# Reordering the first products, the end of the HGRN stage and the start of the S5 stage in a hybrid decoder step

**Profile.** One profiled execution on the slowest core, in us unless ns is written; L12 is line 12 of the kernel. 1 busy time (PEld: TensorE's weight loads), 2 busy tenths in 40 slices (PEclk: granted clock), 3 DMA queues, 4 the chain that ended last, 5 costly groups with the idle time before them and its releaser, 6 DMA issues.

```text
span 2280.1 us, 43576 instructions
## 1 busy us (share of the span) xinstructions
PE 2248.5 (99%) x18152; PEld 2217.3 (97%) x18152; DVE 1210.3 (53%) x1708; ACT 679.8 (30%) x836; POOL 2.2 (0%) x15
## 2 busy tenths in 40 slices
PE   9999999999999899999999999999989999999998
PEld 9999999999999799999999999999989999999998
DVE  5767775467778754433344674234367444423343
ACT  5222222344545332211223322122333332212223
POOL 0000000000000000000000000000000000000000
PEclk9999999999999999999999999999999999999999
DMA  4324543333232053223413323232374232223312
GB/s 136 92 81 119 144 122 95 95 93 94 77 90 63 29 146 106 76 77 108 109 55 94 92 74 85 84 90 69 103 227 149 82 91 76 78 76 90 89 58 76
DMA packets 401465, 215.97 MB, mean 95 GB/s; under 512 B 30849, under 2 KB 394578, under 8 KB 401362
## 3 DMA queue, kind: packets, MB, share of 16 engines
q1 hardware_dynamic: 388834, 201.44, 31.8%
q10 hardware_dynamic: 12528, 13.08, 1.7%
HBM read 195.37 MB, written 23.30 MB: 96 GB/s over the span
## 4 chain that ended last, share of the span: by engine, by line
PE 93%; DVE 4%; ACT 1%; DMA 1%; issue 1%; SPq 0%; DVEq 0%; ACTq 0%
PE ps L2033 87%; PE ps L2212 2%; PE ps L1996 1%; DVE w_lo L1183 1%; DMA wb<-wb_d 1%; PE ps L2402 0%; PE ps L2290 0%; DVE o_rs L1764 0%; DMA w_raw<-in_ffn_w_in_dram 0%; PE ps L2377 0%; PE ps L2391 0%; PE ps L2254 0%; PE ps L2263 0%; PE ps L2281 0%; PE ps L2272 0%
## 5 line engine op out<-in xcount | busy, mean ns | idle before, releaser
L2033 PE MATMUL ps<-h_hi,w_hi 128*128 128x288 f32 x3328 | 720.9, 298 | 2.6 <-DVE t_a L1209 2.0
L2033 PE MATMUL ps<-h_hi,w_lo 128*128 128x288 f32 x3328 | 712.1, 296 | 0.0
L2033 PE MATMUL ps<-h_lo,w_hi 128*128 128x288 f32 x3328 | 711.7, 295 | 0.0
L2033 PEld LDWEIGHTS ps<-h_hi,w_hi 128*128 128x128 f32 x3328 | 534.8, 189 | 13.0 <-issue 6.0
L2033 PEld LDWEIGHTS ps<-h_hi,w_lo 128*128 128x128 f32 x3328 | 535.6, 189 | 0.0
L2033 PEld LDWEIGHTS ps<-h_lo,w_hi 128*128 128x128 f32 x3328 | 535.5, 189 | 0.0
L1183 DVE TENSOR_TENSOR w_lo<-w_raw,w_hi 128x2048 fp32r<-128x2048 f32 (+3 forms) x183 | 366.9, 2005 | 131.1 <-ACT w_hi L746 129.4
L746 ACT ACTIVATE w_hi<-w_raw 128x2048 fp32r<-128x2048 f32 (+3 forms) x183 | 307.1, 1678 | 245.9 <-PE ps L2033 236.0
L2033 PE MATMUL ps<-g_hi,w_hi 128*128 128x288 f32 x1408 | 302.0, 296 | 0.0
L2033 PE MATMUL ps<-g_hi,w_lo 128*128 128x288 f32 x1408 | 301.5, 295 | 0.0
L2033 PE MATMUL ps<-g_lo,w_hi 128*128 128x288 f32 x1408 | 301.5, 295 | 0.0
(11 more groups left out here) (367 smaller groups left out, 1669.9 us busy)
## 6 DMA issues: line engine op xcount, KB each, us to landing
w_raw<-in_ffn_w_in_dram SPq DMA_DIRECT2D x176, 512.0 KB, 4.9
w_raw<-in_ffn_w_out_dram SPq DMA_DIRECT2D x64, 384.0 KB, 4.1
w_raw<-in_ffn_w_out_dram SPq DMA_DIRECT2D x64, 320.0 KB, 3.6
w_raw<-in_hgrn_w_in_dram SPq DMA_DIRECT2D x32, 512.0 KB, 5.4
w_raw<-in_s_w_glu_dram SPq DMA_DIRECT2D x16, 512.0 KB, 5.1
wc_d<-c_pow ACTq DMA_DIRECT2D x8, 512.0 KB, 3.4
wb_d<-wb_st ACTq DMA_DIRECT2D x8, 512.0 KB, 4.2
s_in<-in_state_hgrn_dram SPq DMA_DIRECT2D x8, 512.0 KB, 4.9
```

The lines of the kernel that those rows point to most:

```text
L2033: ins = M.matmul(ps[:, 2 * b + h, 0:HALF], w[j][:, at:at + P], v[:, k, h * HALF:(h + 1) * HALF], start=k == 0 and n == 0, stop=k == ph.kt ...
```

**Starting point.**

- time, median of 3 runs (lowest, highest): 2281.86 us (2279.24, 2284.0)
- time of the profiled execution: 2281.86 us
- span of the profiled execution: 2280.1 us
- TensorE matmuls busy: 2248.5 us (99%)
- TensorE weight loads busy: 2217.3 us (97%)
- VectorE busy: 1210.3 us (53%)
- ScalarE busy: 679.8 us (30%)
- granted TensorE clock over the span: 0.997
- TensorE's share of the chain that ended last: 93%

**Task.**

```python
def _trunk(x, ...):
    for i in range(DEPTH):                       # DEPTH = 2
        x = x + 0.5 * _swiglu(_rmsnorm(x, ln_ffn1[i]), ffn1_w_in[i], ffn1_w_out[i])
        h = _rmsnorm(x, ln_mix[i])
        if i % 2 == 0:
            out, s_T = _hgrn2_mixer(h, st_hgrn[j], lbs[i], hgrn_w_in[j], hgrn_gnorm[j], hgrn_w_out[j])
        else:
            out, sr, si = _s5_mixer(h, st_re[j], st_im[j], ...)
        x = x + out
        x = x + 0.5 * _swiglu(_rmsnorm(x, ln_ffn2[i]), ffn2_w_in[i], ffn2_w_out[i])
    return _rmsnorm(x, ln_final), new states

def _swiglu(h, w_in, w_out):
    a, b = jnp.split(h @ w_in, 2, axis=-1)
    return (jax.nn.silu(a) * b) @ w_out

def _hgrn2_mixer(h, s0, lb, w_in, gnorm, w_out):     # 8 heads of 128
    q, f, i, g = jnp.split(h @ w_in, 4, axis=-1)
    fg = lb + (1 - lb) * sigmoid(f);  k = (1 - lb) * sigmoid(-f)
    o, s_T = scan:  S_t = diag(fg_t) S_(t-1) + k_t v_t^T,  o_t = S_t^T q_t
    o = o * rsqrt(mean(o * o) + EPS) * gnorm
    return (o * silu(g)) @ w_out, s_T

def _s5_mixer(h, s0_re, s0_im, ...):                 # 64 groups, 64 complex states each
    s_t = lam_bar * s_(t-1) + b_bar u_t;  y = Re(c s_t) + d * u
    a, gate = jnp.split(gelu(y) @ w_glu, 2, axis=-1)
    return a * sigmoid(gate), last states
```

**Patch.** In the start, ScalarE makes `h_hi` of tiles 0 and 1 and then both halves of the first weight split; VectorE copies tokens 2 and 3 earlier and makes `h_lo` of tile 1 after tokens 3; TensorE does both column tiles of input tile 0, then of tile 1, and so on. In the last HGRN step that has a head (n is None), ScalarE splits the output weights before the hold of level 2, and VectorE makes their `w_lo` after the third pair of levels instead of before it; its reciprocal quarter 1 comes after the fourth pair of levels and quarter 2 before the chain of states. In the S5 stage VectorE computes the decay of the sampled states (`sampled_decay`) before the reciprocal of the norm instead of after the scaling of the first two lifted tiles, without the `settle` (bookkeeping of the program) at its end.

```diff
--- before.py
+++ after.py
@@ -799,16 +799,16 @@
                 nc.scalar.activation(sq_rows[0:n, c, :], x_rows[0:n, c, :], ACT.Square,
                                      accum_out=rows_rs[0:n, c:c + 1]).then_inc(rows_sq, 1)
 
-            def first_split(a, done):
+            def first_split():
 
                 act.wait_ge(w_dma[0], 32)
-                at = slice(a * UNIT // 2, (a + 1) * UNIT // 2)
-                nc.scalar.activation(w_hi[0][:, at], w_raw[0][:, at], ACT.Copy).then_inc(done, 1)
-
-            norm_tile(0, 0, (x_read, 1))
-            first_split(0, first_high)
-            norm_tile(0, 1, (x_read, 2))
-            first_split(1, w_hi_done[0])
+                for a, done in enumerate((first_high, w_hi_done[0])):
+                    at = slice(a * UNIT // 2, (a + 1) * UNIT // 2)
+                    nc.scalar.activation(w_hi[0][:, at], w_raw[0][:, at], ACT.Copy).then_inc(done, 1)
+
+            for m in range(2):
+                norm_tile(0, m, (x_read, m + 1))
+            first_split()
             for m in range(2, NK):
                 norm_tile(0, m, (x_read, m + 1))
                 if 2 < m < 5:
@@ -1026,10 +1026,10 @@
                             root(READS[(ph.kind, ph.name)])
                         else:
                             split(ph, 1, n, ph, n - 1)
+                    elif m is not None:
+                        split(PH[n_ph + 1], 1, 0, ph, None)
                     if m is not None:
                         hold(m, 1 - b, 2)
-                        if n is None:
-                            split(PH[n_ph + 1], 1, 0, ph, None)
                         hold(m, 1 - b, 4)
                     if n is not None and not last:
                         project_f(n, b)
@@ -1225,11 +1225,13 @@
             take_tokens(0)
             take_tokens(1)
             norm_tile(0, 0)
+            take_tokens(2)
             first_rest(0, first_high, first_low)
+            take_tokens(3)
             norm_tile(0, 1)
-            take_tokens(2)
             first_rest(1, w_hi_done[0], w_ready[0])
-            for m in range(3, NK):
+            norm_tile(0, 2)
+            for m in range(4, NK):
                 take_tokens(m)
                 norm_tile(0, m - 1)
             norm_tile(0, NK - 1)
@@ -1794,18 +1796,16 @@
                         if not isinstance(n, int) or n:
                             dve.wait_ge(silu_g, n)
                         take(pre[:], 1, n, 0)
-                    if n is None and m is not None:
-                        rest(PH[n_ph + 1], 1, 0)
                     if m is not None:
                         levels(m, mb, 2)
                     if last:
                         dve.wait_ge(silu_g, n)
                         take(pre[:], 1, n, 0)
+                    if n is None and m is not None:
+                        rest(PH[n_ph + 1], 1, 0)
                     if n is not None and not last:
                         gates(n, b)
                     invert(before, 0)
-                    if n is None:
-                        invert(before, 1)
                     if m is not None:
                         levels(m, mb, 3)
                     if n is not None and not last:
@@ -1817,14 +1817,11 @@
                     if last:
                         gates(n, b)
                         rest(PH[n_ph + 1], 0, 0)
-                    if last:
+                    if n is None or last:
                         invert(before, 1)
-                    if n is not None:
-                        invert(before, 2)
+                    invert(before, 2)
                     if m is not None:
                         chain(m, mb, turn)
-                    if n is None:
-                        invert(before, 2)
                     invert(before, 3)
                     normalise(before)
                     o_rest(before)
@@ -1872,9 +1869,9 @@
                     link.begin(V.tensor_tensor(sampled, s5_in[:], by[0], ALU.mult))
                     link(V.tensor_tensor(crossed[:, ::-1], s5_in[:], by[1], ALU.mult))
                     link(V.tensor_tensor(sampled, sampled, crossed, ALU.add))
-                    link.settle()
 
                 dve.wait_ge(ssq_done, 4 * NK)
+                sampled_decay()
                 dve.wait_ge(sd_done, 5)
                 V.reciprocal(rs8[:], rs8[:]).then_inc(rstd_done, 1)
                 dve.wait_ge(rstd_done, 4)
@@ -1944,7 +1941,6 @@
                 for b in range(2):
                     V.memset(s5_s[b][:, :, :, 0:1], 0.0)
                 scale_lifted(1)
-                sampled_decay()
                 for ct in range(NK):
                     states(ct)
                 z_rest(NK - 2)
@@ -2062,19 +2058,12 @@
                 tokens(m)
             keep_busy(2)
             pe.wait_ge(vec_done, 1)
-            def first_steps(a, m):
-
-                product(PH[0], 0, a, 0, h_hi, h_lo, lambda k: pe.wait_ge(h_ready, k + 1), (m, m + 1))
-
-            first_steps(0, 0)
-            first_steps(0, 1)
-            pe.wait_ge(x_rest_in, 16)
-            tokens(NK // 2)
             for m in range(NK):
-                if m > 1:
-                    first_steps(0, m)
-                first_steps(1, m)
-                if 0 < m < NK // 2:
+                for a in range(2):
+                    product(PH[0], 0, a, 0, h_hi, h_lo, lambda k: pe.wait_ge(h_ready, k + 1), (m, m + 1))
+                if m == 0:
+                    pe.wait_ge(x_rest_in, 16)
+                if m < NK // 2:
                     tokens(NK // 2 + m)
             pe.wait_ge(x_read, NK)
```

**Estimate beforehand.** TensorE, busy 2248.5 of 2280.1 us, was taken to bound the kernel, so added waits would hardly be taken back. Start 1.9, HGRN end 3.9 and S5 1.1 sum to 6.9, giving about 2288.6 us, range 2284.8 to 2291.5.

**Outcome.** Slower: a run takes 0.52% more time than it did.

The changed kernel takes 2293.39 us (median of 8 runs, 2288.39 to 2304.82) against 2281.74 us before (8 runs, 2279.24 to 2286.56): ratio 1.0052, 95% interval 1.0034 to 1.0070. It is slower, by 11.65 us in the medians, and lies above the range of the prediction. The profiled execution took 2292.08 us, with a span of 2290.3 us against 2280.1, so the two traces can account for 10.2 us.

What follows compares the result with a forecast made beforehand.

Steps and rivals of the forecast that it cites:

- The forecast waits of the start: Kernel start: first product about 0.4 us later, then TensorE waits 1.6 for the w_lo half; together +1.9.
- The hold behind the output weight split: End of the HGRN stage: ScalarE's hold of level 2 stands behind the split, so TensorE starts the levels 2.0 us later.
- The moved w_lo of the output product: End of the HGRN stage: w_lo ready at about 769.5, where TensorE wants it at 767.1: +2.4 us.
- the strongest way to a time that is not slower: VectorE reaches output w_lo early enough, later waits take back the start: some 3.5 us remain, 2285.4; within 0.2% 0.14.
- The reciprocal quarter ahead of the chain of states: End of the HGRN stage: moving a reciprocal quarter ahead of the chain gives about 0.5 us back.
- The S5 part: S5 start: sampled decay waits for s_in and delays the reciprocal, which gates u_lift and the first block products: +1.1 us.
- the 2 us which VectorE saves behind it: S5: the 2 us VectorE saves later are time in which it waited for TensorE anyway.
- The failed step: Sum over the three reordered places, 1.9 + 3.9 + 1.1 = 6.9 us, with no term for the clock.

**Why the direction was right and the size too small.**

The change makes the kernel slower because TensorE, busy 99% of the span, waits longer in four places, and because its clock falls to half behind two of them. Of the 10.2 us between the two profiled executions the new waits cost 7.7 net (2.0 at the start, 1.95 and 2.7 at the end of the HGRN stage with 0.5 given back, 1.57 at the start of S5) and the low clock 3.0 (1.5 twice); small shifts elsewhere (-0.6 up to 750 us, +0.9 up to 1680, -0.8 after 1684, most of it shorter waits for a weight DMA) make the rest. Of the parts put into the old kernel one at a time, the reordered end of the HGRN stage cost most (ratio 1.0020, interval 1.0006 to 1.0035), the start and the S5 part 1.0010 each (0.9996 to 1.0025 and 0.9998 to 1.0021), which their times alone do not tell from no change; together 1.0040, the whole change 1.0052 (1.0034 to 1.0070).

**The forecast waits of the start: right in the trace.** It was said that the first product would come 0.4 us later, because ScalarE makes another h_hi ahead of the first weight split, and that TensorE would wait 1.6 us for the second half of w_lo. The trace has 0.34 and 1.52. Part of the 0.34 can be chance: in four traces with the old start the first product begins at 14.21 to 14.44 us, because its weight split waits for a DMA, and in four with the new start at 14.40 to 14.63. (The 0.4 and 1.6 make 2.0 and not the 1.9 that was added up, and 2281.86 + 6.9 is 2288.8 and not 2288.6; neither matters.)

**The hold behind the output weight split: right.** The split can't begin before TensorE ends the last projection, and the hold that the next level scores need stands behind it on ScalarE. Forecast 2.0 us, measured 1.95 (those scores went from 2.93 to 4.88 us late).

**The moved w_lo of the output product: right.** Forecast 2.4 us, measured 2.45 as a wait, 2.7 in the start of the turning of v behind it. So the strongest way to a time that is not slower, in which VectorE has this w_lo early enough, did not come about. The reciprocal quarter ahead of the chain of states was to give back 0.5, and 0.53 came back (9.09 to 8.56 us late): TensorE waited 0.39 longer for `s_end` and 0.91 less for `s_out`.

**The S5 part: right in kind, too small.** The three decay operations ahead of the reciprocal were to cost 1.1 us. They cost 1.57 in the whole change. The forecast took the time of s_in from the trace before, 0.80 us behind the start of the norm sums on TensorE; after the change it was 1.15 behind it, which is 0.35 of the missing 0.47. s_in waits for a DMA that stores u, that of the last input tile but one (ScalarE's idle time names it: 0.48 us before, 0.83 after, 1.17 with this part alone, of which 0.35 to 0.37 is the issue of its own last store). It landed 7.1 us after its issue before, 7.6 after and 7.9 with this part alone. Before the change nothing urgent hung on that landing; the change puts it, with its scatter, on the path of the reciprocal. That the 2 us which VectorE saves behind it are worth nothing was right: it waited for the block products again.

**The failed step: the sum had waits in it and no clock.** The forecast added 1.9, 3.9 and 1.1 us and priced all of TensorE's work at the speed of the kernel before, so the clock stood at nothing without a reason; in the traced run it cost 3.0 us. With these 3.0 and the 0.5 by which the S5 term was too small, the 6.9 come to 10.4 us, against 10.2 between the two profiled executions. Behind the waits of the start the granted clock fell to 0.50 for 3.4 us, and a pair of products took 0.68 us instead of 0.42: the delay went from 2.0 to 3.5 us with no wait in between. Behind the wait for the hold it happened again (763.0 to 766.4 us), and the delay went from 4.9 to 6.4. By the Trainium skill, "TensorE: Matmul & The Clock Gate", section "What's actually happening", a gate lets half or all of the clock's pulses through, by how busy the engine has lately been; the two levels of this trace agree. That the waits bring the low clock on at the start, and not the load there, is borne out by six further traces, one execution each. With the gap open it was low in both kernels that had the gap (18.9 to 22.3, and 16.6 to 23.4 us with the start changed alone); with the gap filled by dummy matmuls, the weights no earlier, it stayed at 1.00 in both; without the changed start it stayed at 1.00 in the three others besides the kernel before, though TensorE waited 0.81 to 1.03 us ahead of its first product in these three, so that wait alone does not do it. Filled, the products behind started at 20.99 us instead of 23.93. That gain is in the traces alone: the timed runs of the two filled kernels have ratios of 1.0027 and 1.0022 to the kernel before, with the gaps open 1.0010.

For the HGRN stage the evidence is thinner. Two traces with the new gap open had the low clock behind it and the one with the gap filled had not, but one of the five kernels that left this stage alone, that with the S5 part changed, had a low clock behind an old wait of 1.8 us nearby. So the new gap may only make likelier what happens there by chance as well. Not every wait counts either: behind the 2.45 us wait for w_lo the clock stayed up, and a low stretch costs little where a wait behind it takes it back. With the HGRN part alone the clock was low from 786.6 to 790.0 us, and the wait for o_lo that follows shrank from 4.6 to 3.3 us. With the start changed alone it was low from 784.6 to 788.0 us, over the norm sums from which o_lo is made, and the wait shrank only to 4.2.

**What stays open.** The medians are 11.65 us apart and the profiled executions 10.2; the runs after spread over 16 us (2288.39 to 2304.82), those before over 7. Only one execution of each kernel has a trace, but every run has its mean granted clock. Over 20 runs of the changed kernel, the 8 of the comparison among them, this was 0.9942 (0.992 to 0.997), over 31 and 19 runs of the kernel before, in other sessions, 0.9955 and 0.9960. The 0.0013 to 0.0018 between them are, as an estimate, 6.0 to 8.2 us more at half the clock in 2290 us, and so at most 3.0 to 4.1 us of time, which agrees with the 3.0 of the traces. The slowest runs after, 2304.82 and 2305.36 us, both have 0.992, the fastest, 2288.30 and 2288.39, both 0.995: 13.7 us more at half the clock, or at most 6.9 of the 17 us between them. So the low clock makes part of the scatter, and the rest is open. For the parts the mean clocks are too close to settle anything: 0.9950 with the start alone and 0.9954 with the HGRN part alone against 0.9955 before, 0.9953 with the S5 part alone against 0.9960. Above all they do not show the low stretch of the HGRN stage in the mean of ten runs. Two filled kernels had a stall of TensorE of 3.66 and 4.74 us at the same turn of the HGRN loop, with a low clock that set in before it ended, and its cause is not in the profile. It is not part of the measured outcome's trace: there the loop runs through without it.

**What to carry to other kernels.**

Where TensorE is busy 99% of the span, price a new wait of a microsecond or two at its length and, as a second case of its own, with a low clock behind it: 1.5 us more each in the traced run here, and 2.7 in another trace, if work and not another wait follows. Before moving a job ahead of another on a helper engine, ask what each waits for: a split that waits for TensorE's last product takes all that stands behind it along. A chain that is newly made to wait for a DMA landing inherits that landing's scatter.

**What the runs showed of the hardware.**

- Waits of 1.01 and 1.52 us, with 1.0 us of products between them, were followed by a granted clock of 0.50 for 3.4 us in one kernel; with waits of 0.78 and 1.51 us in another it was low for 6.8 us, from 0.5 us before the second wait ended. With dummy matmuls in the two waits, which left 0.33 and 0.62 us idle in one kernel and 0.64 and 0.62 in the other, the clock stayed at 1.00. A wait of 0.81 to 1.03 us ahead of the first product, with no second one behind it, left it at 1.00 in three kernels.
- The place and number of low stretches differ between executions in code that did not change: near the end of the HGRN stage one stretch of 3.4 us in the kernel before (788.3 us), but three with the S5 part changed alone (752.4, 783.1 and 789.9 us).
- TensorE can stand still for 3.66 to 4.74 us at a loop turn with nothing in the profile to wait for; it did in two of eight traces, at the same instruction.
